# Differential scores as stacked fp32r products, and scores issued ahead of transposes, in a trunk of attention heads and experts

### Which function is being tuned?

```python
def diff_attention(aq, ak, av, ...):          # 4 heads, 2 maps each, 32 channels a map
    scale = DIFF_QK ** -0.5
    def block(args):                          # 128 queries
        q1b, q2b, qchunk = args
        mask = kchunk[None, :] <= qchunk[:, None]
        s1 = jnp.einsum('bhqd,bhkd->bhqk', q1b, k1).astype(F32) * scale
        s2 = jnp.einsum('bhqd,bhkd->bhqk', q2b, k2).astype(F32) * scale
        p1 = jax.nn.softmax(jnp.where(mask, s1, -jnp.inf), axis=-1)
        p2 = jax.nn.softmax(jnp.where(mask, s2, -jnp.inf), axis=-1)
        return jnp.einsum('bhqk,bhkd->bhqd', (p1 - lam * p2).astype(v.dtype), v)
    ...

def hybrid_mixer(h, w_in, ...):
    proj = h @ w_in                           # (1024 x 1024) @ (1024 x 2564)
    ...
    ya = diff_attention(aq, ak, av, ...)
    yb = conformer_conv(cu, conv_w, ...)      # depthwise, 31 taps, 256 channels
    yc = sliding_window_attention(sq, sk, sv, swa_sink)
    yd = forgetting_attention(fq, fk, fv, ff, fox_fb)
    return jnp.concatenate([ya, yb, yc, yd], axis=-1) @ w_out
```

### What was edited?

The 128 rows of a differential projection (four slices of 32 channels) are rounded to fp32r on ScalarE (`qk_hi`), and VectorE subtracts to get the rest (`qk_lo`). GpSimd issues 16 DMA transfers for each of q0, k0, q1 and k1 (for each of four slices, four copies of 32 partitions) that lay them out so that the 128 rows of one score matmul hold q as hi, hi, lo, lo against k as hi, lo, hi, lo. The score of a map is then one fp32r matmul for each 512 keys, where it was an fp32 matmul of a query tile zeroed outside its 32 rows. The two splits of group 0 stand between convolution taps, those of group 1 behind the last one. On TensorE the scores of step s+2 now stand ahead of the transposes of s. On VectorE the maximum of the first map of a step stands ahead of normalising the step before, and that of the second map behind it.

```diff
@@ tiles
+        qk_hi = nc.alloc_sbuf_tensor_at("qk_hi", [P, S], F32R, offset=gb_at)
+        qk_lo = nc.alloc_sbuf_tensor_at("qk_lo", [P, S], F32R, offset=gb_at + 4 * U)
+        diff_q = [placed(f"diff_q{g}", (16 + 8 * g) * U, 4, S) for g in range(2)]
+        diff_k = [[placed(f"diff_k{g}{n}", ((20 + 8 * g, 12 + 2 * g)[n]) * U, 2, S) for n in range(2)]
+                  for g in range(2)]
+        QK_ORDER = [("q", 0), ("k", 0), ("q", 1), ("k", 1)]
+        SPREAD = 16 * 16
@@ GpSimd
-            nc.gpsimd.memset(qkv0[:, 0:4 * U], 0.0).then_inc(q_zeroed, 1)
-            nc.gpsimd.memset(qkv1[:, 0:4 * U], 0.0).then_inc(q_zeroed, 1)
...
+            def spread(what):
+
+                pool.wait_ge(qk_split, QK_ORDER.index(what) + 1)
+                for n in range(4):
+                    for r in range(4):
+                        lower = (r >= 2) if what[0] == "q" else (r % 2 == 1)
+                        dst = diff_q[what[1]][32 * r:32 * r + 32, n, :] if what[0] == "q" \
+                            else diff_k[what[1]][n // 2][32 * r:32 * r + 32, n % 2, :]
+                        pool.dma_start(dst, (qk_lo if lower else qk_hi)[32 * n:32 * n + 32, :]).then_inc(qk_spread, 16)
+
+            for what in QK_ORDER:
+                spread(what)
@@ TensorE
+                if kind == "diff":
+                    pe.wait_ge(qk_spread, 2 * SPREAD * (group + 1))
...
-                        q, k = Q[slot][:, 2 * parity + m, :], K[slot][:, 0, :]
+                        q, k = diff_q[group][:, 2 * parity + m, :], diff_k[group][parity][:, m, :]
...
                 elif kind == "scores":
-                    scores(what)
+                    if what < 2:
+                        scores(what)
                 elif kind == "turn":
+                    if what + 2 < NS:
+                        scores(what + 2)
                     turn(what)
@@ ScalarE
+                elif what in QK_ORDER:
+                    j = QK_ORDER.index(what)
+                    act.wait_ge(res_ready, NT)
+                    if j:
+                        act.wait_ge(qk_spread, SPREAD * j)
+                    nc.scalar.mul(qk_hi[:, :], src, 32 ** -0.5 if kind == "q" else 1.0).then_inc(qk_rounded, 1)
+                    act.wait_ge(qk_split, j + 1)
+                    act.sem_inc(wide_read, 1)
+                    return
...
-                        for m in range(4):
-                            last = nc.scalar.mul(Q[slot][32 * m:32 * m + 32, m, :], src[32 * m:32 * m + 32, :],
-                                                 32 ** -0.5)
@@ VectorE
+            SPLIT_AFTER_TAP = (28, CONV_K + 6)
+
+            def split_scores(j):
+
+                what = QK_ORDER[j]
+                dve.wait_ge(qk_rounded, j + 1)
+                nc.vector.scalar_tensor_tensor(qk_lo[:, :], wide[item_of[what] % 2],
+                                               32 ** -0.5 if what[0] == "q" else 1.0, qk_hi[:, :].bitcast(F32),
+                                               ALU.mult, ALU.subtract).then_inc(qk_split, 1)
...
                     conv_tap(n)
+                    if n in SPLIT_AFTER_TAP:
+                        split_scores(SPLIT_AFTER_TAP.index(n))
+            for j in range(len(SPLIT_AFTER_TAP), len(QK_ORDER)):
+                split_scores(j)
...
+                    maxima(what, (0,))
                     if what:
                         normalise(what - 1)
-                    maxima(what)
+                    if STEPS[what][1] == "diff":
+                        maxima(what, (1,))
```

More of the change, by code:

```diff
@@ L195, in build @@
         w_ring = cut(N_W * W_SLOT).rearrange("p (n c) -> p n c", n=N_W)
+        gb_at = -(-nc.sbuf_base // 32) * 32
         gb = sb("gb", [P, 2 * U])
@@ L266, in build @@
         q_zeroed = sem("q_zeroed")
+        qk_rounded, qk_split, qk_spread = sem("qk_rounded"), sem("qk_split"), sem("qk_spread")
         dve_step = sem("dve_step")
@@ L354, in build @@
         SLOT_OF = {0: 0, 1: 1, 2: 0, 3: 1, 4: 0}
-        Q_ZEROED = {0: 1, 1: 2, 2: 3, 3: 4, 4: 5}
+        Q_ZEROED = {2: 1, 3: 2, 4: 3}
+        qk_hi = nc.alloc_sbuf_tensor_at("qk_hi", [P, S], F32R, offset=gb_at)
[5 more added lines that the diff above has]
+        SPREAD = 16 * 16
         Y_CHUNK = {"diff": 0, "swa": 4, "fox": 6}
@@ L1288, in projected @@
                     last = nc.scalar.activation(sig[:, n, :], src, ACT.Sigmoid)
+                elif what in QK_ORDER:
[7 more added lines that the diff above has]
+                    return
                 elif kind == "q":
                     act.wait_ge(q_zeroed, Q_ZEROED[group])
-                    if group < 2:
-                        for m in range(4):
-                            last = nc.scalar.mul(Q[slot][32 * m:32 * m + 32, m, :], src[32 * m:32 * m + 32, :],
-                                                 32 ** -0.5)
[L1295 to L1299, removed]
+                    for p in range(2):
+                        m = p if group > 2 else (n - 2) + 2 * p
+                        last = nc.scalar.mul(Q[slot][64 * p:64 * p + 64, m, :], src[64 * p:64 * p + 64, :],
+                                             0.125)
                 elif kind == "k" and group > 2:
@@ L1649, in _, with maxima @@
                     conv_tap(n)
-            def maxima(s):
+                    if n in SPLIT_AFTER_TAP:
+                        split_scores(SPLIT_AFTER_TAP.index(n))
+            for j in range(len(SPLIT_AFTER_TAP), len(QK_ORDER)):
+                split_scores(j)
+            def maxima(s, maps):
                 group, kind, pair, parity, tile = STEPS[s]
                 n = P * len(key_tiles(kind, tile))
-                for m in range(2 if kind == "diff" else 1):
+                for m in maps:
                     item = item_of[("s", s, m)]
```

### What did one profiled run look like?

The page is one execution under the profiler, slowest core; times in us unless marked ns, Lnnn a source line. Parts: engine busy times, 40 slices in busy tenths (PEclk is TensorE's granted clock), DMA queues, the critical chain, the costliest instruction groups (busy, mean ns, idle before and its releaser), DMA issues.

```text
span 2051.9 us, 27752 instructions
## 1 busy us (share of the span) xinstructions
PE 1903.6 (93%) x8296; PEld 1259.2 (61%) x8297; DVE 1109.4 (54%) x1905; ACT 820.2 (40%) x1396; POOL 457.3 (22%) x395
## 2 busy tenths in 40 slices
PE   6999989997998999998998989999999999999991
PEld 3464647564564447886574446777776777777771
DVE  4794525234353215104331747777777777777764
ACT  3014323233354011215302125656665666666654
POOL 4600000101001221000003302333333343334330
PEclk9999999999999999999999999999999999999996
DMA  5310000000024003303202258989999999999975
GB/s 187 103 41 21 1 21 21 1 1 1 1 103 164 31 31 103 103 1 109 82 1 99 104 222 297 342 305 333 312 352 319 353 313 352 315 320 330 322 216 199
DMA packets 100731, 334.91 MB, mean 163 GB/s; under 512 B 20519, under 2 KB 50331, under 8 KB 75712
## 3 DMA queue, kind: packets, MB, share of 16 engines
q1 hardware_dynamic: 76592, 278.20, 36.1%
q0 software_dynamic: 21888, 51.58, 10.4%
q10 hardware_dynamic: 2192, 4.32, 0.5%
HBM read 301.38 MB, written 60.82 MB: 177 GB/s over the span
## 4 chain that ended last, share of the span: by engine, by line
PE 62%; DMA 23%; DVE 5%; ACT 5%; issue 4%; POOLq 0%; SPq 0%; POOL 0%; DVEq 0%; ACTq 0%
DMA acc<-arena,idx_out 22%; PE psum L832 14%; PE psum L1174 7%; PE psum L986 5%; PE psum L1194 4%; PE psum L1033 4%; PE psum L888 4%; PE psum L861 3%; PE psum L1084 3%; PE psum L920 3%; PE psum L805 3%; PE psum L1022 3%; PE psum L1063 2%; PE psum L1077 1%; PE psum L1161 1%
## 5 line engine op out<-in xcount | busy, mean ns | idle before, releaser
L1961 DVE TENSOR_TENSOR gu_lo<-gu_w,gu_hi 128x1024 fp32r<-128x1024 f32 x296 | 343.0, 1220 | 147.2 <-ACT gu_hi L1507 147.2
L1507 ACT CAST gu_hi<-gu_w 128x1024 fp32r<-128x1024 f32 x296 | 288.9, 1059 | 7.5 <-issue 7.5
L832 PE MATMUL psum<-arena 128*128 128x512 f32 (+1 forms) x640 | 281.7, 600 | 8.3 <-issue 3.2
L1194 PE MATMUL psum<-arena 128*128 128x512 f32 x592 | 273.7, 605 | 1.2 <-ACT arena L1534 1.2
L1174 PE MATMUL psum<-gu_hi,xgT_hi 128*128 128x512 f32 x592 | 237.7, 401 | 1.1 <-DVE xgT_lo L1951 1.1
L1174 PE MATMUL psum<-gu_hi,xgT_lo 128*128 128x512 f32 x592 | 231.7, 391 | 0.0
L1174 PE MATMUL psum<-gu_lo,xgT_hi 128*128 128x512 f32 x592 | 231.2, 391 | 0.0
L777 POOL DMA_INDIRECT acc<-arena,idx_out x74 | 131.1, 1772 | 395.3 <-DMA acc<-arena,idx_out 345.5
L832 PEld LDWEIGHTS psum<-arena 128*128 128x128 f32 (+1 forms) x640 | 119.9, 189 | 160.8 <-issue 158.3
L1541 ACT COPY arena<-psum 128x1024 f32<-128x1024 f32 x74 | 75.1, 1015 | 267.6 <-PE psum L1194 172.3
L1657 DVE TENSOR_REDUCE negm<-psum 128x1 f32<-128x256 f32 (+7 forms) x128 | 84.1, 672 | 176.6 <-PE psum L892 176.5
(11 more groups left out here) (270 smaller groups left out, 2832.3 us busy)
## 6 DMA issues: line engine op xcount, KB each, us to landing
gu_w<-in_exp_wg SPq DMA_DIRECT2D x65, 1024.0 KB, 8.2
gu_w<-in_exp_wu SPq DMA_DIRECT2D x65, 1024.0 KB, 8.7
arena<-in_exp_wd SPq DMA_DIRECT2D x65, 1024.0 KB, 9.5
h_res<-arena SPq DMA_DIRECT2D x16, 512.0 KB, 2.6
arena<-h_res SPq DMA_DIRECT2D x16, 512.0 KB, 7.4
arena<-in_xkv SPq DMA_DIRECT2D x8, 1024.0 KB, 7.6
arena<-in_w_in SPq DMA_DIRECT2D x12, 512.0 KB, 6.8
arena<-in_x SPq DMA_DIRECT2D x8, 512.0 KB, 7.2
```

The source lines that it names most:

```text
L832: mm = nc.tensor.matmul(dst[0:m, HALF * half:HALF * half + HALF], w[:, k, c0:c0 + m], hT[:, k, HALF * half:HALF * half + HALF], start=(k = ...
L1194: mm = nc.tensor.matmul(wide[1][:, HALF * c:HALF * c + HALF], hT_exp[:, b, k, :], wd_w[b][:, k, HALF * c:HALF * c + HALF], start=(k == 0), ...
L1507: nc.scalar.copy(gu_hi[b][:, q // 2, U * (q % 2):U * (q % 2) + U], gu_w[b][:, q // 2, U * (q % 2):U * (q % 2) + U]).then_inc(gu_rounded, 1)
L1961: nc.vector.tensor_tensor(gu_lo[b][:, q // 2, cols_q], gu_w[b][:, q // 2, cols_q], gu_hi[b][:, q // 2, cols_q].bitcast(F32), ALU.subtract) ...
```

### How long did it take before?

| what | value |
|---|---|
| time, median of 3 (lowest, highest) | 2053.88 us (2051.0, 2056.42) |
| profiled execution: time, span | 2053.66 us, 2051.9 us |
| busy share of the span: PE, DVE, ACT, POOL | 93%, 54%, 40%, 22% |
| share of PE in the chain that ended last | 62% |
| DMA engines, mean over the span; at most in the first 50 us | 163 GB/s; 192 GB/s |
| gather with indices issued by GpSimd (L777), mean of 74 | 1772 ns |
| first score matmul, first exponential | 170.45 us, 172.97 us |

### What did the forecast say?

The prediction took TensorE to bound the wide differential steps, with VectorE setting the pace after the change. Its sum was 2053.9 - 17 (differential steps) + 11 (late start) + 12 (bare copies), about 2060 us, range 2042 to 2084.

### Did it help?

Slower: a run takes 2.4% more time than it did.

The changed kernel takes 2102.85 us (median of 4 runs, 2101.79 to 2104.24) where the kernel before took 2052.44 us in the runs taken with it: a ratio of 1.0244, 95% interval 1.0225 to 1.0262, so 50 us slower.

What follows compares the result with a forecast made beforehand.

Steps and rivals of the forecast that it cites:

- The copies laid bare: Fox attention steps: value matmuls wait for ScalarE's copies of 0.48 us each, 0.3 to 0.6 us a step, about 12 us added.
- near 1.85 us: Sliding-window attention: the length of a step was forecast to stay near 1.85 us.
- The clock: TensorE's granted clock in the attention steps: the prediction had no term for it.
- The differential steps get 17 us shorter: Differential attention, 32 steps: narrow ones gain 0.1 to 0.4 us, wide ones go from 6.2 to about 5.4; 17 us off.
- TensorE sets the pace there: Wide differential steps: TensorE was taken to set the length of a step, which repeats every 6.19 us.
- cheaper scores: Differential score matmuls stacked in fp32r: both maps of a 1,024-key step shrink from 3.8 us to about 1.2.
- The start is 11 us later: Before attention: rounding, splitting and spreading four Q/K tiles moves the first exponential from 173.0 to about 184 us, 11 us lost.
- the spread: Start: 16 transfers laying out one Q or K tile, 2 MB, between 11 and 28 us, taken as 17.
- VectorE's order: Maxima and normalising on VectorE: no term of its own for the new order; a 1,024-key differential step was priced at 5.4 us.
- The strongest other side: Whole kernel: spreads take 11 us, the start is kept, copies cost half, giving 2044 us; faster was given 0.30.

### Why was the prediction wrong?

The prediction was 2060 us, slower than before, in a range of 2042 to 2084; the kernel took 2102.9 where before took 2052.4. The direction was right, its size was not. The sum took off 17 us for shorter differential steps and put on 11 for a late start and 12 for bare copies, 6 us in all. In the profiled executions, 49.5 us apart, the differential stages gave back 0.3, the late start cost 6.5 and the stages with one map a step (sliding window and fox) 41.4; 2 us came behind the last step. The main cause of the loss is TensorE's new order: it puts the score matmuls ahead of the transposes, so nothing is left for TensorE to do while ScalarE copies the transposed probabilities, and the value matmuls of nearly every step wait for them. TensorE's waits for these copies rose from 21.1 us to 63.1 us. With that order alone put into the kernel before, the time was 2108.5 us; with TensorE's old order put back into the changed kernel it was 2069.1 us; with the new order kept and only the value matmuls moved one step later, the changed kernel took 2042.3 us, 61 us less.

- **The copies laid bare: the mis-sized term.** The prediction named this mechanism and gave it 12 us, on fox steps only, with sliding-window steps "near 1.85 us". The stages with one map a step grew by 41.4 us: 18.8 in the sliding window and 22.6 in fox. About half of that is what the prediction priced. TensorE's idle time in fox rose from 5.2 to 21.5 us, 16 us for the 12 forecast; where both kernels run at full clock the last fox steps grew by 0.66 us each, just above the forecast 0.3 to 0.6. In the sliding window the idle time rose by 3.8 us only, for there 22 of 32 steps had waited for the copies before too; the waits came to 24.1 us against 17.1. A plain step took 2.20 us (2.15 before, not 1.85), and one with a projection 9.21 where it had taken 8.39.
- **The clock: put at nothing.** The other half is TensorE's busy time for the same matmuls, which rose by 21.3 us in these stages (229.2 to 250.5), 15.0 of them in the sliding window. The time at half clock there rose from 13.7 to 57.7 us. The longest stretch ran from 501 to 535 us; in it a sliding-window step took 3.49 us, not 2.20. Both kernels that have the scores first and the values right behind the transposes had one such stretch of 34 us; no other kernel had a stretch of over 11 us at half clock in its sliding-window and fox steps. So the order brings the clock loss with it, but what makes the clock fall wasn't tried by itself and stays open: the wait of 0.61 us ahead of the value matmuls is no difference by itself, as 13 of the last 16 sliding-window steps had a wait for the copies in the kernel before too, 8.7 us in all against 10.3.
- **The differential steps get 17 us shorter: wrong as a term of this sum.** They ended within 0.3 us. The step that failed is "TensorE sets the pace there": it was one of two bounds of nearly one length. The other is a loop of VectorE and ScalarE, normalising, two maxima and a wait of 1.1 to 1.3 us for the second exponential, which the kernel before shows as well; the prediction priced VectorE's step at 5.4 us with 0.4 of waits. With the stacked scores alone, both orders as before, the wide steps kept their length (6.03 us at 1,024 keys), so what the prediction called cheaper scores gained 1.1 us by themselves; with VectorE's new order alone in the kernel before the stages took 194.9 us against 194.2; both together, with TensorE's old order, took 176.6 us, 17.6 less, and a step of 1,024 keys 5.01 us. So the total of the gain was right for a kernel that kept TensorE's order. In the changed kernel the new order holds the transposes behind the second map's scores, which wait for an exponential, and takes the gain back. Of these 17 us, about 6, by the length of the two passes that were held up, are one collision between GpSimd and VectorE in each group, told at the end. The other 11 us are spread over those waits, the steps around projections, and 40.3 us at half clock where that kernel had 23.9; they aren't divided further here.
- **The start is 11 us later: right in kind, too long.** The events came as forecast: a hold-up of the taps, the third split behind the last tap, the fourth tile held until the third was spread. First exponential 179.0 us against 173.0, so 6.0 us. The size that was off is the spread: 17 us assumed, 15.9 us for the first and 12.1 us for the third, which is nearly all of the 5 us between 11 and 6; and the taps were held up 4.7 us, not 6.
- **VectorE's order: not priced at all.** The prediction let it count as part of the gain. With one map a step and TensorE's old order it costs: 12.5 us in the sliding window and 13.7 us in fox with VectorE's order alone in the kernel before. With scores first, as in the changed kernel, the waits of the transposes for normalising were 3.3 us in all, and the one-map stages took 297.4 us where they took 291.1 in the kernel before with TensorE's new order alone. What the two new orders lack is the third move, the values one step later: with it these stages took 239.9 us, against 256.0 before. Whether VectorE's order helps or hurts beside that move was not run.
- **The strongest other side**, 2044 us if the spreads were short and the copies cost half, did not come about: the copies and the clock behind them cost more than three times the 12 us.

### What carries over to other kernels?

When an instruction is moved ahead in one engine's queue, look at what it used to hide where it stood: the score matmuls had covered a copy on another engine, and value matmuls then waited in 91 of 96 steps, where 27 had waited before. A loop over three engines is shortened by moving every member that hangs on the moved one by a step as well; here the changed kernel lost 50 us with the value matmuls in their old place and was 10 us faster than before with them a step later. An order can cost in the clock as well as in waits: about half of what the steps with one map lost was not waiting but slower matmuls. And an engine that is busy for nearly the whole of a step is not shown to set its length: another loop may be just as long, and then either cure alone gives nothing.

### What did the runs show of the hardware?

A GpSimd memset can hold a VectorE instruction for nearly its whole length. In the changed kernel the clearing of a 128x4096 region falls on the first normalising pass of the last differential step, which takes 3.85 us where the same shape takes 0.75 us; the timeline of after:

```profile
235.07 3.52 POOL L720 MEMSET arena<- 128x4096 f32 x1 [49.59 <-PE psum L916]
...
235.27 3.85 DVE L1721 TENSOR_SCALAR arena<-arena,rsum 128x1024 f32<-128x1024 f32 x1
```

The pass ends 0.5 us after the memset. The same happens in group 1 (3.54 us), so together about 3.1 + 2.8 = 5.9 us. With TensorE's old order in the changed kernel the pass began 0.16 us ahead of the memset, and then it was the memset that waited, 4.05 us long in place of 3.52:

```profile
233.43 0.75 DVE L1718 TENSOR_SCALAR arena<-arena,rsum 128x1024 f32<-128x1024 f32 x1
...
233.59 4.05 POOL L720 MEMSET arena<- 128x4096 f32 x1 [46.72 <-PE psum L916]
```

With the stacked scores alone, both orders as before, the memset began at 237.65 us, just ahead of the second pass, a SCALAR_TENSOR_TENSOR, which took its usual 1.28 us. The Trainium skill, "SBUF — State Buffer", section "Who interferes with whom", says that GpSimd and VectorE share a pair of SBUF ports as an exclusive lock, that a tensor_scalar can run in a mode that needs it, and that an instruction with two SBUF inputs collides only with a GpSimd instruction that reads SBUF. The traces agree: 3.85 us for the tensor_scalar pass beside a memset, the later of the two being the one that waits, and 1.28 us for the two-input instruction beside a memset, which only writes.

Each of GpSimd's transfers of 128 KB took 0.49 us of its time in the third spread (a spread is the 16 transfers that lay out one Q or K tile). From the first issue of a spread to the last it was 7.2 us (third) and 7.8 us (first), and the last landed 4.9 and 8.0 us after its issue.

The stretch at half clock that begins in the sliding-window stage is the other surprise: 34 us long, in the two kernels whose TensorE stops in nearly every step for the copies. The value matmuls of two sliding-window steps on the timeline of after, ahead of it and at its start: the gap in front of them is the same, their time goes from 0.62 to 1.08 us.

```profile
494.79 0.62 PE L944 MATMUL psum<-arena 128*64 128x128 f32 x4 [0.61 <-ACT arena L1382]
...
500.68 1.08 PE L944 MATMUL psum<-arena 128*64 128x128 f32 x4 [0.61 <-ACT arena L1382]
```
